# Gated delta rule in an encoder trunk: the state product of the keys is taken from the values before the product with the inverse, and the next head's key norm stands ahead of the output's square

**Profile.** How to read it: one execution, slowest core, us unless ns; L and a number is a source line. 1 busy time by engine, 2 the same in 40 slices (tenths; PEclk the granted TensorE clock), 3 DMA queues, 4 the chain that set the end, 5 groups by cost and what they waited for, 6 DMA issues and landing times.

```text
span 1450.0 us, 24344 instructions
## 1 busy us (share of the span) xinstructions
PE 1419.7 (98%) x9400; PEld 1147.2 (79%) x9400; DVE 556.5 (38%) x1058; ACT 577.1 (40%) x987; POOL 550.8 (38%) x268
## 2 busy tenths in 40 slices
PE   5999999999999999999999999999999999999998
PEld 5977777777777888888888887778788888888887
DVE  3555666666644222220122225774322221022210
ACT  5654445545535242232223334875334232223221
POOL 2542333232322444344434444122345344434432
PEclk9999999999999999999999999999999999999999
DMA  6331111111110423233232243111233323422232
GB/s 234 122 112 60 60 60 45 59 44 46 52 56 25 124 95 105 89 90 109 97 106 78 80 125 95 45 49 45 77 109 102 102 69 102 135 87 88 76 93 78
DMA packets 39230, 124.15 MB, mean 86 GB/s; under 512 B 4192, under 2 KB 5472, under 8 KB 39136
## 3 DMA queue, kind: packets, MB, share of 16 engines
q1 hardware_dynamic: 38976, 122.55, 26.6%
q10 hardware_dynamic: 160, 0.26, 0.1%
HBM read 120.44 MB, written 2.10 MB: 85 GB/s over the span
## 4 chain that ended last, share of the span: by engine, by line
PE 93%; DVE 3%; ACT 2%; issue 1%; DMA 0%; DVEq 0%; SPq 0%; ACTq 0%
PE bank L623 79%; PE bank L953 1%; ACT ws L1256 1%; PE bank L824 1%; PE bank L981 1%; DVE ws L1723 1%; DVE ws L1720 1%; DVE act_lo L1720 1%; PE bank L801 1%; PE bank L1188 1%; PE bank L635 1%; PE bank L1212 1%; PE bank L870 1%; PE bank L1199 1%; PE bank L970 0%
## 5 line engine op out<-in xcount | busy, mean ns | idle before, releaser
L563 POOL TENSOR_TENSOR w_lo<-w_raw,w_hi 128x1024 fp32r<-128x1024 f32 (+1 forms) x248 | 529.8, 2152 | 770.5 <-ACT w_hi L1256 770.5
L623 PE MATMUL bank<-act_hi,w_hi 128*128 128x512 f32 (+1 forms) x1776 | 709.1, 399 | 3.9 <-DVE act_lo L1720 2.6
L623 PE MATMUL bank<-act_hi,w_lo 128*128 128x512 f32 (+1 forms) x1776 | 680.5, 383 | 0.0
L623 PE MATMUL bank<-act_lo,w_hi 128*128 128x512 f32 (+1 forms) x1776 | 679.8, 383 | 0.0
L623 PEld LDWEIGHTS bank<-act_hi,w_hi 128*128 128x128 f32 x1776 | 335.4, 189 | 71.3 <-issue 4.6
L623 PEld LDWEIGHTS bank<-act_hi,w_lo 128*128 128x128 f32 x1776 | 335.0, 189 | 65.6
L623 PEld LDWEIGHTS bank<-act_lo,w_hi 128*128 128x128 f32 x1776 | 335.8, 189 | 58.5 <-issue 2.9
L1256 ACT ACTIVATE w_hi<-w_raw 128x1024 fp32r<-128x1024 f32 (+1 forms) x248 | 228.7, 952 | 92.7 <-PE bank L623 90.6
L1714 DVE TENSOR_TENSOR ws<-bank,ws 128x512 f32<-128x512 f32 x110 | 75.9, 691 | 333.9 <-PE bank L623 323.7
L1256 ACT ACTIVATE ws<-ws 128x512 f32<-128x512 f32 (+2 forms) x120 | 79.7, 665 | 157.9 <-DVE ws L1714 111.8
L2062 DVE TENSOR_TENSOR xT<-xT,bank 128x512 f32<-128x512 f32 (+1 forms) x48 | 33.0, 687 | 258.2 <-PE bank L623 258.2
(11 more groups left out here) (178 smaller groups left out, 957.9 us busy)
## 6 DMA issues: line engine op xcount, KB each, us to landing
w_raw<-w_stream SPq DMA_DIRECT2D x154, 512.0 KB, 3.3
w_raw<-w_out SPq DMA_DIRECT2D x32, 384.0 KB, 3.2
w_raw<-w_down SPq DMA_DIRECT2D x32, 384.0 KB, 3.1
w_raw<-w_down SPq DMA_DIRECT2D x32, 320.0 KB, 3.1
ws<-x_in SPq DMA_DIRECT2D x1, 2048.0 KB, 8.5
ws<-mem_in SPq DMA_DIRECT2D x2, 512.0 KB, 4.8
out<-ws SPq DMA_DIRECT2D x1, 1024.0 KB, 4.2
out<-ws SPq DMA_DIRECT2D x1, 768.0 KB, 3.6
```

Source lines behind the costliest of these rows:

```text
L563: nc.gpsimd.tensor_tensor(w_lo[:, s, 0:width * P], w_raw[:, s, 0:width * P], w_hi[:, s, 0:width * P].bitcast(F32), ALU.subtract).then_inc( ...
L623: mm = nc.tensor.matmul(acc, wt[:, c % RING, wsl], at[:, act0(k0 + k), off:off + n], start=(start and k == 0 and m == 0), stop=(stop and k ...
```

**Starting point.**

| what | value |
|---|---|
| time, median of 3 runs | 1452.02 us (1448.91 to 1452.94) |
| the profiled execution: its time, and the span of its profile | 1451.81 us, 1450.0 us |
| TensorE matmul (PE) busy | 1419.7 us, 98% of the span |
| TensorE weight load (PEld) busy | 1147.2 us, 79% |
| VectorE (DVE), ScalarE (ACT), GpSimd (POOL) busy | 556.5, 577.1, 550.8 us (38%, 40%, 38%) |
| chain of work that ended last | PE 93%, DVE 3%, ACT 2%, issue 1% |
| DMA | 124.15 MB, mean 86 GB/s |

**Task.**

```python
k_beta, v_beta = k * beta, v * beta
m = where(strict, (k_beta @ k.T) * decay, 0)
t_inv = inverse(eye + m)                       # lower triangular
u = t_inv @ v_beta
w = t_inv @ (k_beta * exp(g))
attn_intra = where(tril, (q @ k.T) * decay, 0)
q_dec, k_dec, g_last = q * exp(g), k * exp(g_end - g), exp(g_end)
for each chunk:                                # a scan over the chunks
    v_new = u - w @ state
    o     = q_dec @ state + attn_intra @ v_new
    state = state * g_last + k_dec.T @ v_new
# afterwards: o = rms_norm(o) * silu(z), then the output projection
```

**Patch.** The keys with beta and exp(g) now come from GpSimd (`KBG = PM * EG`, in the transposed layout of the normed keys) and not from VectorE. The product `KBG x ZZ` for four tiles and the copy to `MM` are gone. In the scan, each tile but the first multiplies `KBG` by the state (`x_mm`), VectorE subtracts that from the tile's values in `VB` (`x_done`), and one product with the inverse `ZZ` follows, where before two products were added up in PSUM. The slices of the projection are placed anew: slices 30 and 31, which came after the scan, and the transposes of the next head's values now stand inside the scan, and the next head's key sums come one tile sooner. ScalarE takes the next head's key root (`rr_k`) ahead of the output's square, and VectorE norms the next head's keys ahead of the output's sum.

```diff
...
@@ -411,7 +411,7 @@
         raw_values = ws[:, KR, MEM_LEN:]
 
 
-        BETA, GG, GCUM, GL, EDEC, NBEG, TMP1, TMP2 = range(8)
+        BETA, GG, GCUM, GL, EDEC, _, TMP1, TMP2 = range(8)
 
         def dn(i):
             return dn_s[:, i, :].rearrange("p (h t) -> p h t", h=DN_HEADS)
@@ -579,6 +579,10 @@
 
             def delta(h, following):
                 pool.wait_ge(S.eg_done, h + 1)
+                pool.wait_ge(S.kb_done, h + 1)
+                if due(h):
+                    pool.wait_ge(S.x_mm, (NT - 1) * h)
+                nc.gpsimd.tensor_tensor(w(KBG), w(PM), w(EG), ALU.mult).then_inc(S.kbg_done, 1)
                 pool.wait_ge(S.c_ready, 2 * h + 1)
                 nc.gpsimd.tensor_tensor(w(EG), w(EG), w(CQ), ALU.mult).then_inc(S.qd_done, 1)
                 if due(h):
@@ -841,29 +845,25 @@
                 pe.wait_ge(S.y_done, Y_PER_HEAD * (h + 1))
                 pe.wait_ge(S.kbg_done, h + 1)
                 for t in range(NT):
-                    mm = nc.tensor.matmul(bank[:, D[2], t * P:(t + 1) * P], tt(KBG, t), tt(ZZ, t), start=True, stop=True)
-                mm.then_inc(S.nw_mm, 1)
-
-                for t in range(NT):
                     n = NT * h + t
                     if due(n):
                         pe.wait_ge(S.v_done, n)
-                    v_acc = bank[:, D[3], 0:P]
-                    mm = nc.tensor.matmul(v_acc, tt(ZZ, t), tt(VB, t), start=True, stop=(t == 0))
                     if t:
-                        if t < NT - 1:
-                            fill(23 + 2 * t, 24 + 2 * t)
-                        elif h + 1 < DN_HEADS:
-                            key_sums_dn(h + 1)
-                        pe.wait_ge(S.nw_done, h + 1)
                         pe.wait_ge(S.s_done, 3 * h + t)
-                        mm = nc.tensor.matmul(v_acc, tt(MM, t), state[:], start=False, stop=True)
-                    mm.then_inc(S.v_mm, 1)
+                        nc.tensor.matmul(bank[:, D[2], 0:P], tt(KBG, t), state[:], start=True, stop=True
+                                         ).then_inc(S.x_mm, 1)
+                        fill(*((26, 27), (29, 30), (31, 32))[t - 1])
+                        pe.wait_ge(S.x_done, 3 * h + t)
+                    nc.tensor.matmul(bank[:, D[3], 0:P], tt(ZZ, t), tt(VB, t), start=True, stop=True
+                                     ).then_inc(S.v_mm, 1)
                     o_acc = bank[:, D[5], t * P:(t + 1) * P]
                     pe.wait_ge(S.qd_done, h + 1)
                     if t:
                         nc.tensor.matmul(o_acc, state[:], tt(EG, t), start=True, stop=False)
-                    fill(min(24 + 2 * t, 29), min(25 + 2 * t, 30))
+                    if t < NT - 1:
+                        fill(24 + 3 * t, 25 + 3 * t)
+                    elif h + 1 < DN_HEADS:
+                        value_transposes(h + 1)
                     pe.wait_ge(S.v_done, n + 1)
                     if t < NT - 1:
 
@@ -871,10 +871,11 @@
                                          start=True, stop=True).then_inc(S.s_mm, 1)
                     pe.wait_ge(S.at_done, h + 1)
                     mm = nc.tensor.matmul(o_acc, ws[:, E0, t * P:(t + 1) * P], tt(AT, t), start=(t == 0), stop=True)
+                    if t < NT - 2:
+                        fill(25 + 3 * t, 26 + 3 * t)
+                    elif t == NT - 2 and h + 1 < DN_HEADS:
+                        key_sums_dn(h + 1)
                 mm.then_inc(S.o_done, 1)
-                fill(30, 32)
-                if h + 1 < DN_HEADS:
-                    value_transposes(h + 1)
 
             def last_output_sums():
 
@@ -1380,7 +1381,6 @@
             act.wait_ge(S.ba_dve, 7)
             a(dn_s[:, GL, :], bank[:, D[2], 0:32], ACT.Exp).then_inc(S.ba_act, 1)
             a(dn(EDEC), dn(TMP1), ACT.Exp).then_inc(S.ba_act, 1)
-            a(dn(TMP2), dn(GCUM), ACT.Exp).then_inc(S.ba_act, 1)
 
             def silu_qk(h):
                 act.wait_ge(S.acc_free, TILE0["dn"] + 4 * h + 2)
@@ -1460,12 +1460,13 @@
                 if following:
                     silu_v(h + 1)
                 act.preload_act_table_set("natural_log_exp_and_others")
+                if following:
+                    rr_k(h + 1)
                 act.wait_ge(S.o_done, h + 1)
                 if not following:
                     a(w(E1), psum(D[5]), ACT.Square).then_inc(S.osq, 1)
                     return
                 a(psum(D[0]), psum(D[5]), ACT.Square).then_inc(S.osq, 1)
-                rr_k(h + 1)
                 act.wait_ge(S.o_sum, h + 1)
                 if due(h):
                     act.wait_ge(S.oss, h)
@@ -1490,7 +1491,7 @@
                 u = layer * MEM_HEADS + j
                 act.wait_ge(S.acc_free, TILE0[f"mq{layer}"] + j + 1)
                 if u == 0:
-                    act.wait_ge(S.nw_mm, DN_HEADS)
+                    act.wait_ge(S.x_mm, (NT - 1) * DN_HEADS)
                 if due(u):
                     act.wait_ge(S.mq_ss, u)
                 a(w(SQ_Q[layer]), w(RAW_Q[layer][j]), ACT.Square).then_inc(S.mq_sq, 1)
@@ -1858,10 +1859,9 @@
             cp(dn_s[:, GCUM, :], bank[:, D[1], 0:32]).then_inc(S.ba_dve, 1)
             dve.wait_ge(S.ba_dve, 6)
             sub(dn_s[:, TMP1, :], bank[:, D[2], 0:32], dn_s[:, GCUM, :]).then_inc(S.ba_dve, 1)
-            dve.wait_ge(S.ba_act, 7)
-            stt(dn(NBEG), dn(BETA), -1.0, dn(TMP2), ALU.mult, ALU.mult).then_inc(S.ba_dve, 1)
+            dve.wait_ge(S.ba_act, 6)
             V.tensor_scalar(dn(TMP1), dn(GCUM), -1.0, None, ALU.mult).then_inc(S.ba_dve, 1)
-            dve.wait_ge(S.ba_dve, 9)
+            dve.wait_ge(S.ba_dve, 8)
 
             def normed_k(h):
                 dve.wait_ge(S.rr_done, 2 * h + 2)
@@ -1914,12 +1914,13 @@
                 if due(h):
                     o_finish(h - 1)
                 dve.wait_ge(S.ktr_done, h + 1)
-                mul(w4(KBG), psum4(D[5]), dn_bcast(NBEG, h)).then_inc(S.kbg_done, 1)
                 mul(w4(KDEC), psum4(D[5]), dn_bcast(EDEC, h)).then_inc(S.kdec_done, 1)
                 fill(0, 1)
                 for k in range(1, LEVELS):
                     n = (LEVELS - 1) * h + k
                     dve.wait_ge(S.p_mm, n)
+                    if k == 1:
+                        dve.wait_ge(S.kbg_done, h + 1)
                     if k < LEVELS - 2:
                         mul(per_tile(w(PM)[:, 0:P]), per_tile(psum(D[3], P)), small(SMALL_LEVEL0 + k)
                             ).then_inc(S.p_done, 1)
@@ -1952,14 +1953,16 @@
                         fill(1, k - 2)
                 dve.wait_ge(S.gg_done, 2 * h + 2)
                 mul(w(AT), psum(D[0]), w(DD)).then_inc(S.at_done, 1)
-                dve.wait_ge(S.nw_mm, h + 1)
-                cp(w(MM), psum(D[2])).then_inc(S.nw_done, 1)
                 for t in range(NT):
+                    if t:
+                        dve.wait_ge(S.x_mm, 3 * h + t)
+                        sub(tt(VB, t), tt(VB, t), bank[:, D[2], 0:P]).then_inc(S.x_done, 1)
                     dve.wait_ge(S.v_mm, NT * h + t + 1)
                     cp(tt(E0, t), bank[:, D[3], 0:P]).then_inc(S.v_done, 1)
                     if t == NT - 1:
                         break
-                    fill(2, t + 1)
+                    if t:
+                        fill(2, t + 1)
                     dve.wait_ge(S.s_mm, 3 * h + t + 1)
                     if t == 0:
                         cp(state[:], bank[:, D[4], 0:P]).then_inc(S.s_done, 1)
@@ -1967,8 +1970,12 @@
                         dve.wait_ge(S.s_done, 3 * h + t)
                         stt(state[:], state[:], dn(GL)[:, h, t:t + 1], bank[:, D[4], 0:P], ALU.mult, ALU.add
                             ).then_inc(S.s_done, 1)
+                    if t == 0:
+                        fill(2, 1)
                     if following and t == 1:
                         split_k(h + 1)
+                if following:
+                    normed_k(h + 1)
                 squares_ = psum(D[0]) if following else w(E1)
                 dve.wait_ge(S.osq, 2 * h + 1)
                 dve.wait_ge(S.q_sq, h + 1)
@@ -1976,8 +1983,6 @@
                 fill(3)
                 dve.wait_ge(S.sz_done, h + 1)
                 stt(w(SZ), psum(D[5]), col("out_norm"), w(SZ), ALU.mult, ALU.mult).then_inc(S.o_t1, 1)
-                if following:
-                    normed_k(h + 1)
 
             conv_tile(0, 1)
             conv_tile(0, 2)
```

More of the change, by code:

```diff
@@ L236, in yoco_kernel @@
             tz_done = sem("tz_done")
-            nw_mm = sem("nw_mm")
-            nw_done = sem("nw_done")
+            x_mm = sem("x_mm")
+            x_done = sem("x_done")
             v_mm = sem("v_mm")
```

**After the run.** Run time stayed within half a per cent, up by 0.18%.

The changed kernel took 1453.43 us (median of 20 runs, 1451.05 to 1454.82) against 1451.10 us before (20 runs, 1448.87 to 1452.94): a ratio of 1.0018, 95% interval 1.0012 to 1.0024 (the ratios in this document are taken over all runs; the quotient of the two medians is 1.0016). It is slower by 1.7 to 3.5 us, inside the band of 0.3%.

A forecast was written before the change was run, and what follows sets the result against it. TensorE, busy 98% of the span, was taken to bound the kernel. A loss of 0.4 us per head over seven heads (+2.8 us), less 0.9 us in the last, gave +2 us: 1454 us, range 1446 to 1459.

The forecast's parts named there:

- main mechanism: TensorE between heads: a removed product pays only if no wait takes its place; waits of 0.8 to 1.3 us per head expected.
- the forecast loss: Whole kernel: +2.8 us over seven heads, less 0.9 us in the last head, giving +2 us.
- The removed product: Keys times inverse on TensorE: eight matmuls of 1.05 us with their tail, about 0.9 us per head, 7 us over eight.
- The scan was to end 0.8 us later: Scan's end: two slices and the value transposes, 1.75 us, go ahead of it, making it about 0.8 us later.
- TensorE was to wait 0.8 to 1.3 us per head: Key transposes: about 2.4 us of work stays behind the scan, so TensorE waits 0.8 to 1.3 us for the gated output.
- The case that the forecast named against itself: Output's chain shortens by as much as the slices moved: the 7 us come out whole, 1445 us; over 0.3% faster 0.22.
- The next head's key root: On ScalarE between the table load (1.28 us) and the output's square: may hold the square up by 0.4 us.
- From the scan's last product to the next key product: Passage between heads: 5.15 us before, estimated 4.4 to 5.0 us after, with the scan's end 0.8 us later.
- A loss of 0.4 us per head: Net loss between heads, 0 to 0.6 us each, say 0.4 us; +2.8 us over seven heads.
- The last head: Last head: a gain of 0.9 us, taken off the +2.8 us lost over the other seven.
- the scan had slack: Follow-up rival, slices put back where they were: the product's gain comes out, 1445 to 1447 us; no chance given.
- the place of the output sums alone: Control's rival, sums two slices later on TensorE: period of 39.0 us or less, 1450 to 1451 us; no chance given.

**Why the prediction was right, and which of its terms were off.**

The prediction said 1454 us, 1446 to 1459, most likely within 0.3%; the kernel took 1453.43 us, 1.0018 of the kernel before. Its main mechanism was right: a new wait takes the removed product's gain back. That the time itself was met to within 0.6 us is partly luck: the forecast loss was +2 us, and the part of the kernel that the change touches lost 0.92 us in the profiles. The forecast also started from 1452.02 us, the median of 3 runs, where 20 runs put the kernel before at 1451.10 us.

**The main cause.** The removed product is worth about what was forecast, and a new wait takes it back. TensorE is busy 7.0 us less, and it waits 8.4 us at the transposes of the next head's keys, 1.2 us in each of seven heads, where the matmuls of the kernel before show no such wait. The wait comes from the order: to cover the longer scan (state product, subtraction, product with the inverse), two slices of the projection and the value transposes went ahead of the scan's end, and what TensorE has left behind it (2.2 us) is shorter than the row of ScalarE and VectorE operations that must be done there (3.2 us to the end of the gated output). With the gated output ahead of the eviction of the fourth convolution tile on VectorE, and nothing else changed, the wait fell to 4.2 us and the time to 1451.24 us, 1.0002 of the kernel before. With TensorE's output sums moved two slices later as well, so that it didn't run into the same row again, the distance from one head's key product to the next (the period) fell from 39.33 to 38.78 us, the way from the first head's key product to the eighth's by 3.98 us, and the time to 1449.76 us, 0.9998 of the kernel before.

**Point by point.**

- The product was said to be worth 0.9 us per head. With the product kept and everything else in the new order, the period was 40.54 us, against 39.33 us without it. That is 1.21 us, of which 0.27 us is a longer wait at the key transposes (10.3 us against 8.4 us over seven heads); the rest is near 0.9 us.
- The scan was to end 0.8 us later although the product is gone. In the profiles the scan's last product started at 307.22 us in the changed kernel and at 306.49 us before, 0.73 us later.
- TensorE was to wait 0.8 to 1.3 us per head for the gated output. It waited 8.4 us over seven waits, 1.2 us each. This is the step that carried the forecast. The case that the forecast named against itself, an output's chain that shortens by as much as the slices moved, did not come: the gated output ended 3.23 us behind the scan's last product, against 3.16 us before.
- The next head's key root, now ahead of the output's square on ScalarE, was to hold the square up by 0.4 us. That was wrong: the square started 0.47 us behind the scan's last product, against 0.42 us before. The table load was done at 306.42 us and the root's first half started at 306.43 us, early enough. The key norm, which stands behind the root and ahead of the output's sum on VectorE, did move the sum back by 0.25 us, but the gated output ended only 0.07 us later against the scan. The root and the norm put back behind cost 0.29 us per head, so this part of the change is a gain.
- From the scan's last product to the next key product 4.4 to 5.0 us were estimated. It took 4.53 us, at the short end, since the chain up to the gated output grew by 0.07 us and not by 0.4 us.
- A loss of 0.4 us per head, 2.8 us over seven heads, was mis-sized. The period grew by 0.05 us (39.28 to 39.33) and the seven distances by 0.65 us, of which 0.34 us lie in the first. Besides the root, one old wait was left out of the sum. Before, the weight load of the first tile's state update idled 0.5 us in each head (4.0 us over eight), while VectorE copied the removed product from PSUM ahead of the values that this update needs; with the product, the copy and this idle time went. From the first tile's product with the inverse to its last product it took 1.47 us before and 1.15 us after, so that wait was worth about 0.3 us per head.
- The last head was said to gain 0.9 us. That was wrong: the last head with the start of the memory attention took 0.27 us more. It has the same row behind its scan and nothing to fill the time: TensorE waits 0.84 us there for the output's sum.

So the touched part cost 0.92 us in the profiled pair (0.65 and 0.27), not 2. In that pair 1.6 us more were lost in an untouched part, where TensorE ran at half its granted clock from 890 to 893 us in the changed kernel and at full clock before; TensorE's first operation, 0.5 us sooner, gave some of it back. Over all runs the measured 2.3 us leave 1.4 us beyond the touched part, and the record points to the clock for most of it. The mean granted clock was 0.997 or lower in 16 of the changed kernel's 20 runs, and in 9 of 41 runs of the kernel before, taken beside the experiments on two chips. At 1.6 us for each such run (16 of 20 less 9 of 41) that is 0.9 us on average, an estimate. The rest, and why the changed kernel meets the lower clock more often, stay open.

**What the rivals came to.** That the scan had slack and the slices were moved for nothing is ruled out: with the slices where they were before, and the product gone, the wait at the key transposes vanished, the state product waited 8.8 us for the state instead, and the kernel took 1457.08 us. Each place for the slices leaves one of two gaps open: inside the scan, or behind it. That GpSimd's new product is what TensorE waits for is not borne out: in the profile of the changed kernel none of TensorE's waits in the delta heads is put down to GpSimd. That the place of the output sums alone is worth time is ruled out by the control: moved without the other edit, the period stayed at 39.33 us.

VectorE's operations in that row take 0.68 to 0.74 us each. The page "VectorE: DVE Perf Modes" of the Trainium skill, in its section on the TRN2 errata, gives 691 ns for an fp32 add of two tensors of 512 elements per partition; the trace agrees (0.68 to 0.70 us for the norm, the sum and the subtraction, all operations on two fp32 tensors of that size). The runs here only reordered the row; whether one of its operations can be made shorter was not tried.

**What to carry to other kernels.**

When an engine is kept busy by slices of other work, those slices are a fixed stock: moving one to cover a new gap opens the gap it came from, so count what the other engine still has to do behind the old place (here 3.2 us until the gated output is done, 307.22 to 310.45 us, against 2.2 us of TensorE's work up to the key transposes, 307.22 to 309.43 us). A removed product pays only if no such wait takes its place; where the wait comes up, look for the operation in the other engine's row that this engine needs first, and put that ahead of those that nobody waits for. After such a swap look for the next instruction that needs the end of the same row: taking 4.2 us off a wait of 8.4 us won 2.1 us between the key products of the first and the last head, and 4.0 us once the second place was moved too. Judge such an edit by the stretch that it touches, at equal clock: that best order came to 0.9998 of the kernel before in whole time, although 3.3 us less passed between those key products, and the mean granted clock of its runs was lower (0.9955 against 0.9978).

**What the runs showed of the hardware.**

The prediction had no term for the clock. TensorE idled 2.3 us ahead of a transposition near 889 us in both kernels, and the granted clock then fell to 0.50, 1.2 GHz, from about 890.0 to 893.4 us in the changed kernel and stayed at 2.4 GHz in the kernel before. The line of the kernel before, and then that of the changed kernel:

```profile
888.96 1.13 PE L1158 MATMUL bank<-ws,sq_c 128*128 128x512 f32 x2 [2.30 <-ACT ws L1256]
```

```profile
889.39 1.55 PE L1159 MATMUL bank<-ws,sq_c 128*128 128x512 f32 x2 [2.32 <-ACT ws L1257]
```

At the lower level the 128x512 matmuls start 0.43 us apart, at the higher 0.23 us, and the fall cost 1.6 us. The profiles of all eight kernels have this idle time, 2.30 to 2.32 us long, and in five of them the clock fell behind it, in three it did not. So the same idle time has the fall in one execution and not in another, and a comparison of two profiles can differ by 1.6 us for that alone. The page "TensorE: Matmul & The Clock Gate" of the Trainium skill says in its Part 1 that the clock gate goes by how busy TensorE has been recently, in a rhythm that doesn't start with the kernel, so the same kernel can show it differently from run to run; the changed kernel's 20 runs agree, with a mean granted clock of 0.995 in one and up to 0.998 in others.
